# An empty slot behind the first expert of lists 1 and 3, in the expert stage of a two-layer mixture-of-experts step

## The edit

Constants gain a row for the slack (free slots less used ones) and the gap that each list wants, 0, 1, 0, 1. On the chip, a list's gap is kept only where the slack over all lists is at least 2 and the list itself has a free slot. The list's later experts then begin one slot later, its number of free slots drops by the gap, and the first expert's end is moved over the empty slot, so that this slot counts as the first expert's. The diff, whole:

```diff
--- before.py
+++ after.py
@@ -61,7 +61,9 @@
 PER_LIST = NE // N_LISTS
 SP_LISTS = 2
 VIRTUAL = 64
-ROUTE_PARTS = (("more", N_MORE), ("sums", (NE + 2 * N_LISTS) * NE), ("base", NE + 2 * N_LISTS), ("cum", (2 * N_LISTS + 1) * 2 * N_LISTS),
+GAPS = (0, 1, 0, 1)
+N_BASE = NE + 2 * N_LISTS + 1
+ROUTE_PARTS = (("more", N_MORE), ("sums", N_BASE * NE), ("base", N_BASE), ("gap", N_LISTS), ("cum", (2 * N_LISTS + 1) * 2 * N_LISTS),
                ("shift", N_LISTS), ("row_end", NE), ("slot_end", NE), ("slot_no", N_SLOTS), ("own", N_SLOTS), ("beyond", N_SLOTS),
                ("rank", SLOT))
 ROUTE_W = sum(n for _, n in ROUTE_PARTS)
@@ -534,7 +536,8 @@
             tb_n[0] += (4 * n + 31) // 32 * 32
             assert tb_n[0] <= 2560
             return at(name, [P, n], Z + 123 * K + 512 + tb_n[0] - (4 * n + 31) // 32 * 32)
-        list_base = table("list_base", NE + 2 * N_LISTS)
+        list_base = table("list_base", N_BASE)
+        list_gap = table("list_gap", N_LISTS)
         list_over = table("list_over_and_free", 2 * N_LISTS)
         list_cum = table("list_cumulated", 2 * N_LISTS + 1)
         list_w = table("list_row_shift", N_LISTS)
@@ -627,8 +630,8 @@
         SUM_STEPS = 8
         LOGIT_STEPS = 4
         ROUTE_STEPS = 15
-        ROW_STEPS = 42
-        TAB_STEPS = 61
+        ROW_STEPS = 47
+        TAB_STEPS = 67
@@ -2212,6 +2215,11 @@
                         ins.then_inc(r_st, 1)
                         dve.wait_ge(r_st, n_st[0])
+                    def step_alone(ins):
+
+                        n_st[0] += 1
+                        ins.then_inc(r_st, 1)
+
                     def ranks(dst, v, n):
                         jj = v.unsqueeze(3).to_broadcast([P, n, 4, 4])
@@ -2256,7 +2264,7 @@
                     rk, cnt = psum[:, 2, 0:TT * NE], psum[:, 2, TT * NE:(TT + 1) * NE]
                     rt_at = dict(zip([n for n, _ in ROUTE_PARTS], itertools.accumulate([0] + [n for _, n in ROUTE_PARTS])))
                     rc = {n: routes[:, rt_at[n]:rt_at[n] + w] for n, w in ROUTE_PARTS}
-                    n_sum, n_cum = NE + 2 * N_LISTS, 2 * N_LISTS + 1
+                    n_sum, n_cum = N_BASE, 2 * N_LISTS + 1
                     by_list = lambda x: x.unsqueeze(2).to_broadcast([P, N_LISTS, N_TILES])
                     lists3 = lambda x: x.rearrange("p (q s) -> p q s", q=N_LISTS)
@@ -2270,8 +2278,15 @@
                                            n_over[:, :].unsqueeze(1).to_broadcast([P, n_sum, NE]), ALU.mult))
                     step(dve.tensor_reduce(list_base[:, :], pairs, AX.X, ALU.add))
                     step(dve.tensor_tensor(list_base[:, :], list_base[:, :], rc["base"], ALU.add))
-                    beyond, short = list_base[:, NE:NE + N_LISTS], list_base[:, NE:n_sum]
-                    step(dve.tensor_scalar(list_over[:, :], short, 0.0, None, ALU.max))
+                    beyond, short, slack = list_base[:, NE:NE + N_LISTS], list_base[:, NE:n_sum - 1], list_base[:, n_sum - 1:n_sum]
+                    step_alone(dve.tensor_scalar(list_over[:, :], short, 0.0, None, ALU.max))
+                    step(dve.scalar_tensor_tensor(out=list_gap[:, :], in0=slack.to_broadcast([P, N_LISTS]), scalar=float(sum(GAPS)),
+                                                  in1=rc["gap"], op0=ALU.is_ge, op1=ALU.mult))
+                    step(dve.tensor_tensor(list_gap[:, :], list_gap[:, :], list_over[:, N_LISTS:2 * N_LISTS], ALU.min))
+                    step_alone(dve.tensor_tensor(list_over[:, N_LISTS:2 * N_LISTS], list_over[:, N_LISTS:2 * N_LISTS], list_gap[:, :], ALU.subtract))
+                    step_alone(dve.tensor_tensor(beyond, beyond, list_gap[:, :], ALU.add))
+                    later = list_base[:, 0:NE].rearrange("p (q j) -> p q j", j=PER_LIST)[:, :, 1:PER_LIST]
+                    step(dve.tensor_tensor(later, later, list_gap[:, :].unsqueeze(2).to_broadcast([P, N_LISTS, PER_LIST - 1]), ALU.add))
                     cums = ends_flat[:, 0:n_cum * 2 * N_LISTS].rearrange("p (r f) -> p r f", f=2 * N_LISTS)
                     step(dve.tensor_tensor(cums, rc["cum"].rearrange("p (r f) -> p r f", f=2 * N_LISTS),
                                            list_over[:, :].unsqueeze(1).to_broadcast([P, n_cum, 2 * N_LISTS]), ALU.mult))
@@ -2319,6 +2334,8 @@
                             finish_rows(t + 1)
                     step(dve.scalar_tensor_tensor(out=exp_end[:, :], in0=n_over[:, :], scalar=1.0, in1=list_base[:, 0:NE], op0=ALU.add, op1=ALU.add))
+                    first_end = exp_end[:, :].rearrange("p (q j) -> p q j", j=PER_LIST)[:, :, 0]
+                    step(dve.tensor_tensor(first_end, first_end, list_gap[:, :], ALU.add))
                     own_ends = own_c[:, :].rearrange("p (q s j) -> p q s j", q=N_LISTS, s=N_TILES)
                     step(dve.tensor_tensor(own_ends, exp_end[:, :].rearrange("p (q j) -> p q j", j=PER_LIST)[:, :, 0:PER_LIST - 1].unsqueeze(2)
                                            .to_broadcast([P, N_LISTS, N_TILES, PER_LIST - 1]),
@@ -2562,8 +2579,10 @@
     cum[0:N_LISTS + 1, 0:N_LISTS] = lower
     cum[N_LISTS + 1:, N_LISTS:] = lower[0:N_LISTS]
     route = {"more": np.arange(1, N_MORE + 1) * SLOT + 0.5,
-             "sums": np.concatenate([same & (e[None, :] < e[:, None]), in_list, -in_list]),
-             "base": np.concatenate([e % PER_LIST + N_TILES * of, np.full(N_LISTS, PER_LIST - N_TILES), np.full(N_LISTS, N_TILES - PER_LIST)]),
+             "sums": np.concatenate([same & (e[None, :] < e[:, None]), in_list, -in_list, np.full((1, NE), -1.0)]),
+             "base": np.concatenate([e % PER_LIST + N_TILES * of, np.full(N_LISTS, PER_LIST - N_TILES), np.full(N_LISTS, N_TILES - PER_LIST),
+                                     [N_SLOTS - NE]]),
+             "gap": GAPS,
              "cum": cum, "shift": SLOT * (VIRTUAL - N_TILES * (q4 + 1)), "row_end": SLOT * N_TILES * (of + 1) - 0.5,
              "slot_end": N_TILES * (of + 1), "slot_no": k, "own": PER_LIST * (k // N_TILES), "beyond": k % N_TILES - N_TILES,
              "rank": np.arange(1, SLOT + 1)}
```

## The computation

```python
def moe(h, w_router, router_bias, w_gate_l, w_up_l, w_down_l):
    ...
    best = jnp.argmax(grp_score, axis=-1)
    in_best = jax.nn.one_hot(best, N_EXPERT_GROUPS, dtype=F32)[:, :, None] > 0
    masked = jnp.where(in_best, grp, -jnp.inf).reshape(-1, N_EXPERTS)
    _, idx = lax.top_k(masked, TOP_K)
    ...
    gate = jnp.einsum('td,edf->tef', t, w_gate_l)
    up = jnp.einsum('td,edf->tef', t, w_up_l)
    act = jax.nn.silu(gate) * up * combine[..., None].astype(gate.dtype)
    return jnp.einsum('tef,efd->td', act, w_down_l).reshape(B, N, D)
```

## Where the time went without the edit

| what | value |
|---|---|
| time, median of 3 runs | 1915.39 us (1914.45 to 1916.06) |
| span of the profiled execution | 1917.3 us |
| PE busy | 1719.5 us, 90% |
| DVE busy | 956.8 us, 50% |
| mean of the DMA traffic | 160 GB/s |
| chain that ended last: waits for expert weights (xw) | 4% |
| chain: matmuls of the expert stage, L2465 and L2478 | 3% and 1% |
| stretch of the expert steps, second layer | about 1686 to 1876 us |

### Profiler output for the unedited kernel

The page is one execution under the profiler, slowest core; times in us unless marked ns, Lnnn a source line. Parts: engine busy times, 40 slices in busy tenths (PEclk is TensorE's granted clock), DMA queues, the critical chain, the costliest instruction groups (busy, mean ns, idle before and its releaser), DMA issues. The chain is left out here.

```text
span 1917.3 us, 34709 instructions
## 1 busy us (share of the span) xinstructions
PE 1719.5 (90%) x13363; PEld 1347.9 (70%) x13363; DVE 956.8 (50%) x1849; ACT 720.9 (38%) x1394; POOL 501.2 (26%) x268
## 2 busy tenths in 40 slices
PE   5999999989999997888679999789899999777993
PEld 4899866679999974222278998567899998622232
DVE  4285476785667434111283853766756662601114
ACT  4453365553343431111154434655543342211113
POOL 1303510055546402000111023400655562200004
PEclk8999999999999998999879999999999999899996
DMA  7512277833342418997452221000323232789855
GB/s 278 197 45 67 91 254 248 271 120 132 138 149 66 167 66 314 356 330 292 134 179 103 67 67 37 1 1 1 111 66 100 67 116 85 282 316 408 288 177 197
DMA packets 170648, 305.95 MB, mean 160 GB/s; under 512 B 12531, under 2 KB 123251, under 8 KB 169717
## 3 DMA queue, kind: packets, MB, share of 16 engines
q1 hardware_dynamic: 146352, 227.07, 34.2%
q10 hardware_dynamic: 18372, 55.69, 7.9%
q0 software_dynamic: 5760, 20.97, 2.9%
HBM read 517.87 MB, written 41.68 MB: 292 GB/s over the span
## 5 line engine op out<-in xcount | busy, mean ns | idle before, releaser
L2465 PE MATMUL psum<-xw,h_T 128*32 128x512 f32 x1792 | 209.6, 615 | 25.9 <-DMA xw<-w_expert 23.7
L182 PE MATMUL psum<-whi,h_hi 128*128 128x256 f32 x720 | 210.0, 292 | 0.5 <-ACT v_tok L1012 0.5
L818 POOL TENSOR_TENSOR wlo<-raw,whi 128x2048 fp32r<-128x2048 f32 x25 | 115.3, 4610 | 362.6 <-ACT whi L898 362.6
L182 PE MATMUL psum<-whi,h_lo 128*128 128x256 f32 x720 | 203.5, 283 | 0.0
L182 PE MATMUL psum<-wlo,h_hi 128*128 128x256 f32 x720 | 203.5, 283 | 0.0
L2465 PEld LDWEIGHTS psum<-xw,h_T 128*32 128x32 f32 x1792 | 55.6, 112 | 159.5 <-issue 120.3
L978 ACT ACTIVATE prob<-psum,small_stats 128x640 f32<-128x640 f32 (+1 forms) x160 | 112.1, 706 | 134.6 <-DVE small_stats L1381 134.4
L1381 DVE TENSOR_REDUCE small_stats<-psum 128x1 f32<-128x640 f32 (+1 forms) x160 | 107.2, 712 | 97.0 <-PE psum L1685 72.5
L2361 DVE TENSOR_TENSOR gated_x<-psum,sig_x 128x256 f32<-128x256 f32 x28 | 11.9, 425 | 271.3 <-ACT sig_x L2073 271.3
L182 PEld LDWEIGHTS psum<-whi,h_hi 128*128 128x128 f32 x720 | 137.5, 191 | 3.0 <-issue 1.8
L182 PEld LDWEIGHTS psum<-wlo,h_hi 128*128 128x128 f32 x720 | 137.9, 192 | 0.0
(11 more groups left out here) (375 smaller groups left out, 4097.4 us busy)
## 6 DMA issues: line engine op xcount, KB each, us to landing
xw<-w_expert SPq DMA_DIRECT2D x376, 512.0 KB
xw<-w_expert ACTq DMA_DIRECT2D x296, 512.0 KB
raw<-w_in SPq DMA_DIRECT2D x46, 1024.0 KB, 5.4
wm_rest<-w_mod SPq DMA_DIRECT2D x40, 1024.0 KB, 5.3
y_rows<-y_sel SPq DMA_DIRECT2D x100, 128.0 KB, 7.3
h_sel<-h_rows ACTq DMA_DIRECT2D x22, 512.0 KB, 7.5
wm<-w_mod SPq DMA_DIRECT2D x4, 2048.0 KB, 16.6
raw<-w_out SPq DMA_DIRECT2D x8, 1024.0 KB, 5.1
```

Of the source, the lines that this page charges most:

```text
L182: mm = pe.matmul(dst, st, mv[q], start=start and n == 0, stop=stop and n == 2)
L818: pool.tensor_tensor(wlo[i % 2][:, :, :], raw[i % 2][:, :, :], whi[i % 2][:, :, :].bitcast(F32), ALU.subtract).then_inc(w_lo, 1)
L2465: mm = pe.matmul(psum[list_rows(q), i % 2, :], hT[i % 2][:, kc, q, :], xw[q][c][:, k * 512:(k + 1) * 512], start=(kc == 0), stop=(kc == KD ...
```

## Forecast, written ahead of the run

TensorE and expert-weight loads were taken to alternate as the limit. From 1915.4 us, 14 us of spreading gain was subtracted and 2 us of added VectorE operations added, giving 1903, stated as 1904 us, range 1888 to 1919 us.

## On the chip

New time over old: 0.9911, so faster.

| what | before | after |
|---|---|---|
| time, median | 1915.32 us | 1896.77 us (1896.21 to 1900.18) |
| ratio, 95% interval | | 0.9911 (0.9899 to 0.9923) |
| span of the profiled execution | 1917.3 us | 1898.1 us |
| start of the first to start of the last expert matmul, layer 1 | 201.1 us | 182.6 us |
| start of the first to start of the last expert matmul, layer 2 | 196.1 us | 191.5 us |

A forecast was written before the change was run, and what follows sets the result against it.

The forecast's parts named there:

- The limit around the change: At the expert steps TensorE (11.3 us a step) and expert weight loads (7.6 us each) take turns as the limit.
- No byte of weights is added by the empty slots: In the shifted lists the empty slot holds the first expert again, so its load is skipped: no byte added.
- what was feared most: Slots taken push an overflow into one more list: one more 7.6 us load without spreading, 1925 us; slower overall 0.22.
- The clock beside the waits: TensorE's granted clock drops in slices beside waits for weight loads before the expert matmuls, put at another 10 us.
- The gain, a third of 42 us of waits and slow clock, 14 us: Shifting lists 1 and 3 by one step spreads bunched expert loads over both layers, recovering 14 us.
- The second layer gains less because its transfers are saturated early: The second layer's early part is saturated for tens of us; only the later deadline helps there.
- The cost of the six small VectorE operations added to each layer, 2 us on the path in all: Five of six precede the row scatter, 0.16 to 0.17 us each: about 0.9 us a layer, some 2 us in all.

## Looking back

### Why the prediction was right on the mechanism, and what it mis-sized

The prediction was 1904 us, a gain of 11.4 us; measured were 1896.8 us, a gain of 17 to 18.5 us. The main cause is the one it named: the four lists' changes of expert fell into the same steps (a step computes one slot of each list), a step of 11.3 us of matmuls hides one expert's load (3.1 MB, 7.6 us at 412 GB/s) but mostly not two and never three, and the empty slots moved those of lists 1 and 3 into steps in which at most one other list loads. In the first layer the lists that load in one step went from 2, 2, 0, 2, 1, 0, 3, 0, 2, 0 (steps 2 to 11) to 1, 2, 1, 1, 1, 1, 2, 1, 1, 1, with the same twelve loads, and its expert steps from 201.1 to 182.6 us. TensorE's waits for loads there lay in the steps with two or three loading lists: 16.9 us before, 9.1 of them in the one step with three, and 9.1 us after, 8.6 of them in the two steps with two. Four runs show that it is spreading of bytes: with the loads cut to half their bytes the kernel takes 1862.8 us without gaps and 1862.5 us with them; with all four lists delayed by the same step the first layer takes 195.0 us, as it does with none delayed; and with all the new operations but no gap the kernel takes 0.9991 (0.9978 to 1.0004) of the time before. Not shown is whether it also matters which two lists load in one step, as lists 0 and 1 share a queue for their loads, and lists 2 and 3 another.

- **The limit around the change** (TensorE and the weight loads take turns as the limit): right. TensorE's idle time before the expert matmuls was 43.3 us and became 29.9 us, and with half the bytes it is 4.9 us without gaps and 6.3 us with them.
- **No byte of weights is added by the empty slots**: right, 305.95 against 305.97 MB, and the kernel with the new operations but no gap moves 305.97 MB too. So what was feared most, one more load of 7.6 us because rows that run over the end of a list are pushed into one more list, did not happen on these inputs. It is not excluded on others: of the two kernels with half loads, whose second layer is routed in another way, the one with gaps moved 268.22 MB and the one without 266.65 MB, a difference of six pieces of 256 KB, one expert's load.
- **The clock beside the waits** (put at 10 us in all): right that it is part of the account. The same matmuls were busy for 317.6 us before and 309.4 us after, 8.2 us less. Against the kernel with the new operations but no gap, which has the table of before, it is 3.0 us less, so this term is known only to several us. In the two kernels with half loads the same matmuls are busy for 301.0 and 299.8 us, so with the table of before at most 11 to 18 us were lost beside the waits.
- **The gain, a third of 42 us of waits and slow clock, 14 us**: this step was mis-sized; the kernels' times give 17 to 18.5 us. The third was chosen, not read, so that 14 us came near is in part luck. The table of slots, worked out from the counts, shows the first layer almost evenly spread, and the profiles put 12 us (against the kernel with no gap) to 18.5 us (against the kernel before) there alone, and 4.3 to 4.6 us in the second layer.
- **The second layer gains less because its transfers are saturated early**: it gained less, as said, but the reason was incomplete. Lists 0 and 3 need 16 and 18 slots of 14 there, so list 3 has no empty slot to give, the change acts on list 1 only, and step 3 goes from two loading lists to three. Of the 12.4 us that TensorE still waits for loads in that layer, 10.2 us lie in this step.
- **The cost of the six small VectorE operations added to each layer, 2 us on the path in all**: this step failed. The rows' places are ready 7.8 us after the ranks' product in place of 7.2 us, so the operations take what was forecast or less. But the second layer's step 1 starts 38.6 us behind that product (1640.9 to 1679.45 us), before 38.8 us (1654.4 to 1693.20 us), and the kernel with the operations alone is no slower: by its interval they cost 0.8 us at most. Somewhere between the table and that step, where the first tile's matmuls and the scatter's transfers lie, the delay is taken up; which of them does it was not tried.

These are the rows of two new operations in the kernel after (busy, mean ns, idle before), as short as forecast:

```profile
L2285 DVE TENSOR_TENSOR list_gap<-list_gap,list_over_and_free 128x4 f32<-128x4 f32 x1 | 0.2, 163 | 0.0
...
L2338 DVE TENSOR_TENSOR expert_slot_end<-expert_slot_end,list_gap 128x4 f32<-128x4 f32 x1 | 0.2, 167 | 0.0
```

The forecast lay 7.2 us too high. Of these, 0.6 us come from rounding the sum of 1903.4 us up, up to 2 us from the cost that was not paid, and the rest, about 5 us, from the gain that was put too low.

### What to carry to other kernels

Where several streams prefetch into single buffers and change their weights in the same step, write down how many loads fall on each step: a shift of half of the streams by one step can even out the transfers where there are idle slots (here it gained 17 us of 1915). It is the shift of streams against each other that counts, not a later deadline for all, and the table of loads for each step, worked out from the data, says where the waits will lie. Together with the measured waits it put the kernels with one gap and with four gaps at 1909, 1908 and 1911 us, and they took 1908.75, 1909.38 and 1910.58 us, while a third of the waits and the slow clock, taken without it, was several us off. A gain found this way holds for the counts it was worked out for: the second layer, with two full lists, gained 4 us where the first gained 12 to 18 us.

### What the runs showed of the hardware

A wait for loads can cost more than its own length, as TensorE's clock can fall in it. The dearest step in the kernel after is step 3 of its second layer, in which three lists load (windows of 10 us: busy time of TensorE and of the other engines, granted clock, share of the DMA engines, GB/s):

```profile
1702.00:1712.00 10.00, 5.04 (x32) 1.00 (x32) 0.00 (x0) 0.82 (x1) 0.00 (x0) 0.82 1.03 413
1712.00:1722.00 10.00, 9.15 (x60) 2.30 (x64) 1.05 (x2) 0.51 (x2) 0.00 (x0) 0.67 0.35 137
1722.00:1732.00 10.00, 10.00 (x94) 3.57 (x90) 1.20 (x3) 2.15 (x4) 0.00 (x0) 1.00 0.96 361
```

Behind a window in which TensorE was busy for half of the time, the granted clock is 0.67 on average in the next one, and 60 matmuls fill 9.15 us where 94 fill 10 us at the full clock. The single matmuls show the two levels, 592 ns at 2.4 GHz and up to 1062 ns at 1.2 GHz. In the two kernels with half loads the first layer has no such wait and no matmul over 617 ns. The Trainium skill, "TensorE: Matmul & The Clock Gate", section "HAM oscillation — how this bites in real kernels", says that waits for transfers between bursts of matmuls throttle the engine again; the trace agrees, with 0.67 behind this wait. Not every wait does it: in the kernel with a gap in all four lists TensorE was busy for 4.52 us of the window from 863 to 873 us, and the granted clock was 1.00 in that window and in the next.

Unexpected was how long the transfers stay full even after the change: its second layer still runs at 397 to 415 GB/s from 1732 to 1792 us. The Trainium skill, "DMA: Bandwidth & Descriptors", section "Bandwidth", gives 435 GB/s as the ceiling of the fabric; the windows shown here reach 417 GB/s. The same section of the Trainium skill says that for transfers between HBM and SBUF the HBM side binds, at about 358 GB/s. These transfers, mostly weight loads and on one core, run above that, at 397 to 415 GB/s, and the measurement decides. With half the bytes the first layer's steps take 169 us, so by these profiles some 14 us of the 182.6 us of the changed kernel's first layer are still the price of the loads.
